# ConvFFN of a decoder layer on TensorE: up products by one level of Strassen's scheme in its Winograd form, down products as one accumulation per token range

### What does this kernel compute?

```python
D_MODEL, D_FF, CONV_WIDTH = 1024, 2816, 3
x = x + mixed @ w_o
hn2 = rms_norm(x, norm2)
ua, ub = jnp.split(hn2 @ ffn_up, 2, axis=-1)                # ffn_up (1024, 5632)
ua_c, ffn_new = causal_dwconv(ua, ffn_prev, ffn_conv_w)     # three taps along the tokens
x = x + (jax.nn.silu(ua_c) * ub) @ ffn_down                 # ffn_down (2816, 1024)
y = rms_norm(x, norm_final)
```

### What does the change do?

With gain-scaled activations and `ffn_up` cut in two along each of the three dimensions (features 512 + 512, gate and value columns, tokens 536 + 536), seven products P1 to P7 of sums of quarters take the place of the eight quarter products. One product is 4 blocks x 2 chunks of 268 columns x 3 matmuls, 24 in all. Three of them (P1, P5, P6) start a PSUM accumulation and the other four go on in one of the three. VectorE makes four sums of weight quarters per block, the low parts of seven weight tiles, and the sums that give gate and value; GpSimd computes nothing there. The 28 operand tiles are made once, at the start. The results of the hidden layer go to memory (`inner_save`). The down products then come in a stage of their own: three token ranges (384, 384, 304) by two halves of the output features, six passes, each one accumulation over all 22 blocks in four PSUM banks. Their weights and the hidden rows are loaded again in pieces. The residual comes back from memory, and the final norm, turn and store of the first two token ranges are put between the passes. All loops are unrolled.

```diff
@@ -2266,6 +2266,46 @@
 Handover = namedtuple("Handover", "split_lo splits s_valued sample_values s_result sample_results")
+HALF = TOK // 2
+QTR = HALF // 2
+UP = ("P1", "P5", "P2", "P3", "P6", "P7", "P4")
+OPENING = ("P1", "P5", "P6")
+FIRST_STEP = ("P1", "P5", "P2", "P3", "P6", "P7")
+THIRDS = ((0, 384), (384, 384), (768, TOK - 768))
+MG = KB // 2
+PASSES = 2 * len(THIRDS)
+DOWNS = PASSES * FB
+W_SLOTS = 6
+H_FLIGHT = 6
+LATE = 17
+
+
+def place_of(core, name, j):
+
+    at = {"P1": 0, "P2": 0, "P5": 4, "P3": 4}.get(name, 6 if j % 2 else 2)
+    return core.ps[:, at:at + 2, 0:QTR]
+
+
+def fast_product(pe, core, name, j, wh, wl, bh, bl, before=None):
+
+    out = place_of(core, name, j)
+    for k in range(4):
+        if before:
+            before(k)
+        for c in range(2):
+            cols = slice(c * QTR, (c + 1) * QTR)
+            for n, (w, b) in enumerate(((wh, bh), (wh, bl), (wl, bh))):
+                last = pe.matmul(out[:, c, :], w[:, 128 * k:128 * k + 128], b(k)[:, cols],
+                                 start=(name in OPENING and k == 0 and n == 0),
+                                 stop=(k == 3 and n == 2), skip_group_check=name not in OPENING)
+    return last
...
+    p, us, b = x[:, 0, :], [x[:, 1, 0:TOK], x[:, 2, 0:TOK]], x[:, 3, 0:TOK]
+    e1, u2, q = [x[:, 4, N2], x[:, 5, N2]], x[:, 6, N2], x[:, 7, N2]
...
+    H_SLOTS = len(room)
...
+    hsave = nc.dram_tensor("inner_save", [FB, 128, TOK], F32)
...
+    products = [(0, n) for n in FIRST_STEP]
+    halves = [(0, n) for n in UP[:4] + ("P6", "P7", "P4")] + [(1, n) for n in ("P1", "P6", "P5", "P2", "P7")]
+    for j in range(1, FB):
+        products += [(j, "P1"), (j - 1, "P4")] + [(j, n) for n in ("P6", "P5", "P2", "P7", "P3")]
+        halves += [(j, "P3"), (j + 1, "P1"), (j, "P4")] + [(j + 1, n) for n in ("P6", "P5", "P2", "P7")]
+    products.append((FB - 1, "P4"))
+    halves = [h for h in halves if h[0] < FB]
+    product_at = {h: n + 1 for n, h in enumerate(products)}
+    half_at = {h: n + 1 for n, h in enumerate(halves)}
...
+        def store_h(j):
+            sp.wait_ge(h_ok, j + 1)
+            sp.dma_start(hsave.ap()[j], us[j % 2]).then_inc(h_out[j % 2], 16)
...
+            sp.dma_start(d_raw[y][:], wdown[128 * f:128 * f + 128, 512 * g:512 * g + 512]).then_inc(d_in[y], 16)
...
+            sp.dma_start(h_raw[o % H_SLOTS][:, 0:w], hsave.ap()[f][:, a:a + w]).then_inc(h_in[o % H_FLIGHT], 16)
...
+        def up(j, name):
+            i = UP.index(name)
+            pe.wait_ge(w_lo, half_at[j, name])
+            if name == "P1":
+                after(pe, c11_ok, j)
+            elif name == "P5":
+                after(pe, c12_ok, j)
+            elif name == "P6":
+                after(pe, c21_ok, j - 1)
+                if j == 1:
+                    pe.wait_ge(rb_ok, 2)
+            elif name == "P2":
+                pe.wait_ge(e1_ok, j + 1)
+            elif name == "P3":
+                pe.wait_ge(q_ok, j + 1)
+            elif name == "P7":
+                pe.wait_ge(u2_ok, j + 1)
+            else:
+                pe.wait_ge(c22_ok, j + 1)
+            hi, lo = up_w[name]
+            fast_product(pe, core, name, j, hi, lo, lambda k: oph[4 * i + k], lambda k: opl[4 * i + k],
+                         (lambda k: pe.wait_ge(o_lo[name], k + 1)) if j == 0 else None).then_inc(prod, 1)
...
+        pe.wait_ge(rb_ok, 1)
+        spread_roots((8,))
+        for j in range(1, FB):
+            up(j, "P1")
+            up(j - 1, "P4")
+            for name in ("P6", "P5", "P2", "P7", "P3"):
+                up(j, name)
+        up(FB - 1, "P4")
...
+        def down(s, f, m):
+            t, w = s // 2, THIRDS[s // 2][1]
+            n, o = FB * s + f, FB * t + f
+            hi, lo = d_hi[n % W_SLOTS], d_lo[n % W_SLOTS]
+            for z, (a, c) in enumerate(((hi, h_hi), (hi, h_lo), (lo, h_hi))):
+                last = pe.matmul(core.ps[:, MG * (s % 2) + m, 0:w], a[:, 128 * m:128 * m + 128], c[o % H_SLOTS][:, 0:w],
+                                 start=(f == 0 and z == 0), stop=(f == FB - 1 and z == 2))
+            if f == FB - 1:
+                last.then_inc(acc_done, 1)
+            elif m == MG - 1 and not (s == PASSES - 1 and f >= LATE):
+                last.then_inc(d_used, 1)
...
+        for s in range(PASSES):
+            if s == 0:
+                pe.wait_ge(c11_ok, FB)
+                pe.wait_ge(c21_ok, FB - 1)
...
+            else:
+                pe.wait_ge(ev, MG * (s - 1))
...
+            late = LATE if s == PASSES - 1 else FB
+            for f in range(late):
+                extras(s, f)
+                arrived_at(s, f)
+                for m in range(MG):
+                    down(s, f, m)
+            for m in range(MG):
+                for f in range(late, FB):
+                    if m == 0:
+                        arrived_at(s, f)
+                    down(s, f, m)
+        turn_rows(6)
+        turn_rows(7)
+        sum_y(2)
+        turn_rows(8)
...
+        def hi_w(j, name):
+            source = raws[buf(j)]
+            if name in ("P1", "P2"):
+                act.wait_ge(a_in[buf(j)], 32 * uses(j))
+                src = source["a11" if name == "P1" else "a12"]
+            elif name == "P4":
+                act.wait_ge(b_in[buf(j)], 32 * uses(j))
+                src = source["a22"]
+            else:
+                y = {"P5": 0, "P6": 1, "P7": 2, "P3": 3}[name]
+                act.wait_ge(s_ok[y], j + 1)
+                src = (s1, s2, s3, s4)[y][:]
+            if j:
+                act.wait_ge(prod, product_at[j - 1, name])
+            act.activation(up_w[name][0][:], src, ACT.Copy).then_inc(w_hi, 1)
...
+        def copy_1(j):
...
+            act.activation(two(e1[j % 2]), place_of(core, "P1", j), ACT.Copy).then_inc(e1_ok, 1)
...
+        for j in range(1, FB):
+            following = j + 1 < FB
+            older(j - 1)
+            hi_w(j, "P3")
+            tap(j - 1)
+            copy_1(j)
+            if following:
+                hi_w(j + 1, "P1")
+            hi_w(j, "P4")
+            if following:
+                hi_w(j + 1, "P6")
+            silu(j - 1)
+            if following:
+                for name in ("P5", "P2", "P7"):
+                    hi_w(j + 1, name)
...
+        def x_reload(s):
+            a, w = THIRDS[s // 2]
+            g = s % 2
+            src = core.xsave.ap().rearrange("p (k t) -> p k t", t=TW)[:, MG * g:MG * g + MG, a:a + w]
+            pool.dma_start(x[:, MG * g:MG * g + MG, a:a + w], src).then_inc(x_back[s % 2], 16)
...
+        def weight_sum(j, y):
...
+            if y == 0:
+                ins = dve.tensor_tensor(s1[:], r["a21"], r["a22"], ALU.add)
+            elif y == 1:
+                dve.wait_ge(s_ok[0], j + 1)
+                ins = dve.tensor_tensor(s2[:], s1[:], r["a11"], ALU.subtract)
+            elif y == 2:
+                ins = dve.tensor_tensor(s3[:], r["a11"], r["a21"], ALU.subtract)
+            else:
+                dve.wait_ge(s_ok[1], j + 1)
+                ins = dve.tensor_tensor(s4[:], r["a12"], s2[:], ALU.subtract)
+            ins.then_inc(s_ok[y], 1)
+
+        def lo_w(j, name):
+            r = raws[buf(j)]
+            src = {"P1": r["a11"], "P2": r["a12"], "P4": r["a22"], "P5": s1[:], "P6": s2[:], "P7": s3[:], "P3": s4[:]}[name]
+            hi, lo = up_w[name]
+            dve.wait_ge(w_hi, half_at[j, name])
+            dve.tensor_tensor(lo[:], src, hi[:].bitcast(F32), ALU.subtract).then_inc(w_lo, 1)
...
+            dve.wait_ge(prod, product_at[j, "P5"])
+            dve.wait_ge(e1_ok, j + 1)
+            if j == 0:
...
+            after(dve, c22_ok, j)
+            dve.tensor_tensor(two(q), two(e1[j % 2]), place_of(core, "P5", j), ALU.add).then_inc(q_ok, 1)
...
+        def c12(j):
+            right = p[:, 2 + HALF:2 + TOK]
+            dve.wait_ge(prod, product_at[j, "P3"])
+            dve.wait_ge(u2_ok, j + 1)
+            dve.tensor_tensor(two(right), two(u2), place_of(core, "P3", j), ALU.add).then_inc(c12_ok, 1)
+            dve.wait_ge(c12_ok, j + 1)
+            if j == 0:
+                dve.wait_ge(rb_ok, 2)
+            dve.tensor_tensor(right, right, rb[:, N2], ALU.mult).then_inc(a_ok, 1)
...
+        for j in range(1, FB):
+            following = j + 1 < FB
+            c12(j - 1)
+            newer(j - 1)
+            lo_w(j, "P3")
+            if following:
+                lo_w(j + 1, "P1")
+            convolve(j - 1, 1)
+            if j == 1:
+                weight_sum(2, 0)
+                weight_sum(2, 1)
+            c21(j - 1)
+            convolve(j - 1, 2)
+            lo_w(j, "P4")
+            pair_u2(j)
+            if following:
+                lo_w(j + 1, "P6")
+                weight_sum(j + 1, 2)
+                weight_sum(j + 1, 3)
+            pair_q(j)
+            inner(j - 1)
+            if following:
+                lo_w(j + 1, "P5")
+            c11(j)
+            if following:
+                lo_w(j + 1, "P2")
+            else:
```

(25 more changed lines are left out.)

### What did one profiled run look like?

How to read it: one execution, slowest core, us unless ns; L and a number is a source line. 1 busy time by engine, 2 the same in 40 slices (tenths; PEclk the granted TensorE clock), 3 DMA queues, 4 the chain that set the end, 5 groups by cost and what they waited for, 6 DMA issues and landing times.

```text
span 1910.2 us, 28418 instructions
## 1 busy us (share of the span) xinstructions
PE 1776.6 (93%) x11467; PEld 1679.4 (88%) x11467; DVE 1069.8 (56%) x1863; ACT 511.0 (27%) x744; POOL 594.3 (31%) x321
## 2 busy tenths in 40 slices
PE   4959999999999869887799999999999999999997
PEld 4734999999999857665599999999999999999997
DVE  4364757788889879876443364344344344334335
ACT  3243111112112246655512231211211111111115
POOL 1543333222223322132263233433433433433420
PEclk7979999999999979999799999999999999999998
DMA  7233111222331023354464111111111111111102
GB/s 255 58 94 92 41 53 34 62 79 73 94 89 32 27 88 103 114 164 151 147 226 148 45 41 38 56 44 33 55 44 34 54 44 43 44 44 44 33 16 91
DMA packets 130808, 144.59 MB, mean 76 GB/s; under 512 B 15981, under 2 KB 110925, under 8 KB 130309
## 3 DMA queue, kind: packets, MB, share of 16 engines
q1 hardware_dynamic: 113832, 77.56, 14.2%
q0 software_dynamic: 11920, 46.35, 7.3%
q10 hardware_dynamic: 4978, 19.59, 2.7%
HBM read 123.74 MB, written 19.13 MB: 75 GB/s over the span
## 4 chain that ended last, share of the span: by engine, by line
PE 59%; ACT 2%; DVE 1%; issue 1%; DMA 0%; POOL 0%; DVEq 0%; ACTq 0%
PE ps L229 48%; PE ps L1894 2%; PE ps L1938 2%; PE ps L1876 1%; PE ps L1860 1%; PE ps L1949 1%; PE ps L1975 1%; ACT probs L2082 0%; PE ps L2534 0%; DVE probs_turned L2160 0%; ACT sample_probs L2044 0%; DMA gathered_kv<-in_cache_v,gather_rows 0%; PE ps L1947 0%; DVE probs L2231 0%; PE ps L1962 0%
## 5 line engine op out<-in xcount | busy, mean ns | idle before, releaser
L229 PE MATMUL ps<-act_hi,w_hi 128*128 128x358 f32 (+1 forms) x1080 | 359.7, 333 | 12.9 <-POOL act_lo L464 6.4
L229 PE MATMUL ps<-act_lo,w_hi 128*128 128x358 f32 (+1 forms) x1080 | 353.8, 328 | 0.0
L229 PE MATMUL ps<-act_hi,w_lo 128*128 128x358 f32 (+1 forms) x1080 | 352.8, 327 | 0.0
L229 PE MATMUL ps<-x_gain_lo,w_hi 128*128 128x358 f32 x1056 | 344.8, 326 | 0.0
L229 PE MATMUL ps<-x_gain_hi,w_hi 128*128 128x358 f32 x1056 | 344.6, 326 | 0.0
L229 PE MATMUL ps<-x_gain_hi,w_lo 128*128 128x358 f32 x1056 | 344.4, 326 | 0.0
L551 POOL TENSOR_TENSOR w_lo<-w_raw,w_hi 128x1024 fp32r<-128x1024 f32 (+1 forms) x57 | 138.1, 2423 | 313.0 <-ACT w_hi L546 301.2
L229 PEld LDWEIGHTS ps<-act_hi,w_hi 128*128 128x128 f32 (+1 forms) x1080 | 203.6, 189 | 15.6 <-issue 11.8
L229 PEld LDWEIGHTS ps<-act_lo,w_hi 128*128 128x128 f32 (+1 forms) x1080 | 204.2, 189 | 1.1
L229 PEld LDWEIGHTS ps<-act_hi,w_lo 128*128 128x128 f32 (+1 forms) x1080 | 203.0, 188 | 0.7
L229 PEld LDWEIGHTS ps<-x_gain_lo,w_hi 128*128 128x128 f32 x1056 | 199.3, 189 | 0.2
(11 more groups left out here) (398 smaller groups left out, 3456.8 us busy)
## 6 DMA issues: line engine op xcount, KB each, us to landing
w_raw<-in_ffn_up SPq DMA_DIRECT2D x44, 512.0 KB, 3.8
w_raw<-in_w_in SPq DMA_DIRECT2D x32, 512.0 KB, 3.9
w_raw<-in_ffn_down SPq DMA_DIRECT2D x12, 512.0 KB, 3.4
w_odd_raw<-in_ffn_down SPq DMA_DIRECT2D x10, 512.0 KB, 3.5
x_save<-xt SPq DMA_DIRECT2D x1, 4296.0 KB, 13.1
mix_b<-row ACTq DMA_DIRECT2D x8, 537.0 KB, 3.7
sig_a<-row ACTq DMA_DIRECT2D x8, 537.0 KB, 2.9
sig_a_in<-sig_a ACTq DMA_DIRECT2D x8, 537.0 KB, 3.8
```

Source lines behind the costliest of these rows:

```text
L229: last = pe.matmul(core.acc(out_set)[0:rows, c, :], w(k), b(k)[:, c * CH:(c + 1) * CH], start=(i == 0 and n == 0), stop=(i == kblocks - 1 ...
```

### What were the times without the change?

| | before |
|---|---|
| measured time, median of 3 runs | 1915.12 us (1914.97 to 1922.13) |
| the profiled execution: its own time | 1912.45 us |
| the profiled execution: its span | 1910.2 us |
| PE busy | 1776.6 us (93%) |
| DVE busy | 1069.8 us (56%) |
| ACT busy | 511.0 us (27%) |
| POOL busy | 594.3 us (31%) |
| mean granted TensorE clock | 0.968 of full speed |
| bytes moved by DMA | 144.59 MB |
| L229 (`split_product`) in the chain that ended last | 48% of the span |

### What happened to the run time?

The kernel now needs 2.3% less time.

The changed kernel takes 1875.05 us (median of 4 runs, 1873.72 to 1876.13) against 1918.07 (4 runs of the kernel before, the three above and one of 1921.03): ratio 0.9773, 95% interval 0.9753 to 0.9792. It is faster by 43 us. The profiled execution took 1874.11 us, with a span of 1872.3.

The account below looks back on a forecast made before the run. TensorE was taken to bound the kernel, busy without a gap at full clock. From 1915 us, 63 for up products and 8 at the end come off, 13 for start, handover and stalls are added: 1857 us, range 1840 to 1888.

Parts of the forecast that it names:

- the up products' saving: Up stage: 22 x 144 matmuls at 0.164 us (519 us) become 22 x 168 at 0.1235 (456 us), 63 us less.
- VectorE keeps up: Up loop: VectorE needs some 15 to 16 us per block against 20.7 us of TensorE; small stalls expected.
- VectorE falling behind: Up loop, other side: VectorE lags TensorE by 4 us or more per block, 88 us, about 1945 us; slower: 0.07.
- the 0.6 us assumed: VectorE: an instruction of 1074 columns takes 1.27 us, so about 0.6 us for half.
- The start: Start of the up stage: 28 operand tiles made while products run, 0.6 us each on VectorE; 8 us lost.
- The end: After the last FFN matmul: of 27 us about 12 stay, some 7 us of turning move; 8 us net won.
- The down stage: Down products keep their columns: 260 us before and after, no gain; 5 us lost to handover and stalls.
- turning put between the passes: From the end into the down stage: some 7 us of turning move between the passes.
- handover and stalls: Down stage: 5 us lost.
- The 214 GB/s forecast: Down stage, first two passes: loads about 214 GB/s, which should fit with little to spare.
- the large term: Up products: 63 us less, on the path, from 519 us to 456 us.

### Why was the prediction right, and which of its terms were off?

**The gain comes from the product left out.** The prediction put the up products' saving at 63 us, from 0.1235 us for a matmul of 268 columns. The trace has 0.1237, and the saving is 62 to 65 us, by whether the small matmuls of the old stage are counted in the cost of its products. It is the main cause, and it was shown directly: with a product made twice, so that eight are made per block again, the kernel took 1933.55 us, 58.5 us more than the 1875.05 of the changed one and 16 us more than the kernel before in the same comparison (1917.54). So neither unrolled loops nor relief for GpSimd make the kernel faster; all else that changed costs 16 us on balance. The Trainium skill's page "TensorE: Matmul & The Clock Gate" (Back-to-back issue gap) gives N / 2.4 + 2.5 ns as the isolated gap between two matmuls at the high clock, an estimate of 114 ns at 268 columns. At a granted clock of 1.00 this trace has 124, and the measurement decides.

**VectorE keeps up, as forecast.** The prediction counted 15 to 16 us of VectorE's work per block against 20.7 of TensorE, and named VectorE falling behind as the way to 1945 us. Measured are 325.5 us busy out of 424.6 (77%), 15.9 us per block, with TensorE never waiting. With 52 us of additional sums for VectorE in that stretch, the kernel took 1873.42 us, no more than without them. Single instructions are dearer than the 0.6 us assumed: 0.69 for 512 columns. The Trainium skill's page "VectorE: DVE Perf Modes" (The TRN2 errata) gives (N + 151) / 0.96 ns for such a float32 operation, 691 ns at 512; the trace agrees with 689.

**The start was mis-sized: 19 us lost, not 8.** The prediction priced the operand tiles by the work behind the last x block. It missed that VectorE was already late before the up stage began. The low part of P1's first weight stood in VectorE's order behind sums for later operands, and TensorE idled for 6.75 us before the first up matmul. 4 us more of waits followed, and the granted clock was 0.80 in the idle stretch and 0.78 in the ten microseconds after it, between the chip's levels of 1.00 (2.4 GHz) and 0.50 (1.2 GHz). With 20 of the 28 operand tiles not made, the kernel took 1861.23 us, 13.8 less, and the start stretch fell from 52.0 to 39.2 us with the clock at 1.00. Of the 19.3 us, by estimate, 11.0 are idle time, 4.2 small matmuls that are no part of the products, and 4.0 the lower clock: the same matmuls kept TensorE busy for 40.9 us, and for 36.9 in the kernel without these tiles. Part of VectorE's lateness seems to come from GpSimd, which was busy with low parts for 6.4 of 7 us: an instruction of 536 columns took VectorE 1.85 us beside it and 0.77 later. In the kernel without the tiles a weight sum of 512 columns took 1.83 us beside GpSimd and 0.68 later. No run took this work of GpSimd's away alone, so its share in the 6.75 us is not shown. The Trainium skill's "GPSIMD Engine Reference" (Specifications) says that GpSimd's access to SBUF is shared with VectorE and that contention arises when VectorE reads two SBUF inputs; these rows agree.

**The end was mis-sized too: 23.3 us remain, not 12.** The prediction took the old end of 27 us for norm, turning and stores, and put nothing on which engine waits last. The changed kernel lets GpSimd issue and await the last stores; before, SyncE did both. With SyncE doing both the kernel took 1866.88 us, 8.2 less, and 13.9 us remain behind the last down product, near the 12 forecast. With SyncE issuing and GpSimd waiting as well, it took 1874.16 us again and 20.5 us remained. So it is GpSimd's wait at the very end that costs about 7 us. Before the change GpSimd's last work was over by 1849 us, 61 us ahead of the end.

**The down stage went nearly as forecast.** The prediction had no gain from its products, 7 us for turning put between the passes and 5 for handover and stalls, 272 us in all; it takes 268.8, with 1.6 us of idle TensorE. The 214 GB/s forecast for its first two passes were too few. The trace has 240 there (the last number; the columns are stretch, us, PE, PEld, DVE, ACT, POOL, clock, DMA share, GB/s), and TensorE idled for 0.5 us:

```profile
1580.21:1675.00 94.79, 94.31 (x549) 93.29 (x549) 60.71 (x108) 52.17 (x102) 4.26 (x6) 1.00 0.74 240
```

**Summed up:** the forecast gain was 58 us, the measured one 43, and 37.9 between the two traced executions. Of the 20 us between 58 and 37.9 the start has 11 and the end 11, and 4 lie ahead of the FFN, in unchanged code; the down stage (4) and the products (2) did better than forecast. The time came out within the stated range because the large term was right; the start and the end each cost 11 us more than forecast. The two repairs measured apart, 13.8 and 8.2 us, would together bring 1875 to about 1853 us, an estimate that takes them as independent. The first is no real repair, since it leaves out operands that the layer needs.

### What carries over to other kernels?

Where TensorE is busy without a gap, a scheme with fewer multiplications pays what its columns say, as long as its additions fit on engines with room. What it costs lies at the edges: list the order of the engine that prepares the first operands, count from well before the stage begins, and put first what the first matmul waits for. At the end of a program, look at the time between the last transfer and the end of the span, and at which engine waits last.

### What did the runs show that was not expected?

- GpSimd's wait for the last stores makes the close of the block take 6.9 us instead of 0.2, with SyncE issuing them in both kernels (1874.16 us against 1866.88); with GpSimd issuing and waiting it is 1875.05 us. Why it is slow to leave such a wait was not tried.
- A VectorE instruction of 536 columns with two inputs in SBUF took 1.85 us while GpSimd was busy, and 0.77 us otherwise.
- 52 us of additional VectorE work in the up loop cost nothing measurable (1873.42 us against 1875.05).
- Stalls of TensorE at the start cost twice, in idle time and in clock: 0.90 on average over 52 us, and 1.00 in the run where the stalls shrank from 11.0 to 2.3 us, where the same matmuls kept TensorE busy for 36.9 us instead of 40.9.
